# Longer runs of expert weights per partition, in eight slots of 2 MB

## What was changed

Weight rows are dealt to the partitions in adjacent groups: two gate and up rows (2 x 8 KB) or four down rows (4 x 4 KB) lie behind each other in one partition, so each partition receives one run of 16 KB. A slot is 2 MB wide and there are eight; a pair takes 12 loads in place of 24. To match, hidden features and gate-up results are put into partitions with a stride of 2 or 4 columns, in the transposes and in two copies of ScalarE; the router weights, the gain and the biases follow. The last load of each expert is split in halves of 1 MB (it was halves of 512 KB).

```diff
@@ -61,9 +61,14 @@
 
 SLOT = 2048
 NSLOT = 8
-ESLOT = 16
 MIX_LOADS = 24
-PAIR_LOADS = 24
+GU_ROWS = 2
+DN_ROWS = 2 * GU_ROWS
+EWIDTH = GU_ROWS * 2 * D
+ESLOT = 2 * NSLOT * SLOT // EWIDTH
+GU_LOADS = CH // GU_ROWS
+DN_LOADS = CH // DN_ROWS
+PAIR_LOADS = 2 * (GU_LOADS + DN_LOADS)
 UNROLL = 2
 TURNS = PAIRS // UNROLL
 USES = UNROLL * PAIR_LOADS // ESLOT
...
@@ -363,25 +370,26 @@
 
         def gate_up_done(eng, turn, u, e):
 
-            k = PAIR_LOADS * u + 8 * e + 7
-            eng.wait_ge(slot_used[place(k)], turn * USES + (k // ESLOT + 1))
+            k = PAIR_LOADS * u + GU_LOADS * e + GU_LOADS - 1
+            eng.wait_ge(wide_used[k % ESLOT], turn * USES + (k // ESLOT + 1))
 
         def down_done(eng, turn, u):
 
             k = PAIR_LOADS * u + PAIR_LOADS - 1
-            eng.wait_ge(slot_used[place(k)], turn * USES + (k // ESLOT + 1))
+            eng.wait_ge(wide_used[k % ESLOT], turn * USES + (k // ESLOT + 1))
+
+        def strided(row, c, j):
+
+            return row.rearrange("q (b p j) -> q b j p", p=P, j=j)[:, c // j, c % j, :]
 
         def slot(n):
 
             return ring[:, (n % NSLOT) * SLOT:(n % NSLOT + 1) * SLOT]
 
-        def place(k):
-
-            return (k + NSLOT) % ESLOT
-
         def eslot(k):
-            n = place(k)
-            return ring[:, n * SLOT:(n + 1) * SLOT] if n < NSLOT else more[:, (n - NSLOT) * SLOT:(n - NSLOT + 1) * SLOT]
+
+            home, n = divmod(k % ESLOT, ESLOT // 2)
+            return (ring if home else more)[:, n * EWIDTH:(n + 1) * EWIDTH]
 
 
         w_in_v = w_in[0].rearrange("(c p) n -> p c n", p=P)
...
@@ -433,31 +441,36 @@
 
                 u, k = divmod(kk, PAIR_LOADS)
                 pair = j * (2 * UNROLL) + 2 * u
-                if k < 16:
-                    src = w_gu[0, bass.ds(pair + k // 8, 1), (k % 8) * P:(k % 8 + 1) * P, :]
-                    sp.dma_start(eslot(kk), src.rearrange("e p n -> p (e n)")).then_inc(slot_loaded[place(kk)], 16)
-                elif k < PAIR_LOADS - 2:
-                    r = 2 * P * ((k - 16) // 2)
-                    src = w_dn[0, bass.ds(pair + k % 2, 1), r:r + 2 * P, :]
-                    sp.dma_start(eslot(kk).rearrange("p (k n) -> p k n", k=2),
-                                 src.rearrange("e (k p) n -> p (e k) n", p=P)).then_inc(slot_loaded[place(kk)], 16)
-                elif k == PAIR_LOADS - 2:
-
-                    for half in range(2):
-                        for e in range(2):
-                            r = (CH - 2 + half) * P
-                            sp.dma_start(eslot(kk + e)[:, half * D:(half + 1) * D],
-                                         w_dn[0, bass.ds(pair + e, 1), r:r + P, :].rearrange("e p n -> p (e n)")
-                                         ).then_inc(last_half[e] if half else slot_loaded[place(kk + e)], 16)
+                n = kk % ESLOT
+                if k < 2 * GU_LOADS:
+                    r = (k % GU_LOADS) * GU_ROWS * P
+                    src = w_gu[0, bass.ds(pair + k // GU_LOADS, 1), r:r + GU_ROWS * P, :]
+                    sp.dma_start(eslot(kk), src.rearrange("e (p j) n -> p (e j n)", j=GU_ROWS)
+                                 ).then_inc(wide_loaded[n], 16)
+                    return
+                i, e = divmod(k - 2 * GU_LOADS, 2)
+                rows = w_dn[0, bass.ds(pair + e, 1), i * DN_ROWS * P:(i + 1) * DN_ROWS * P, :].rearrange(
+                    "e (p j) n -> p (e j n)", j=DN_ROWS)
+                if i < DN_LOADS - 1:
+                    sp.dma_start(eslot(kk), rows).then_inc(wide_loaded[n], 16)
+                else:
+                    half = EWIDTH // 2
+                    sp.dma_start(eslot(kk)[:, 0:half], rows[:, 0:half]).then_inc(wide_loaded[n], 16)
+                    if e == 1:
+                        expert_tails(pair, kk)
+
+            def expert_tails(pair, kk):
+
+                half = EWIDTH // 2
+                for e in range(2):
+                    rows = w_dn[0, bass.ds(pair + e, 1), D - DN_ROWS * P:D, :].rearrange(
+                        "e (p j) n -> p (e j n)", j=DN_ROWS)
+                    sp.dma_start(eslot(kk - 1 + e)[:, half:EWIDTH], rows[:, half:EWIDTH]).then_inc(last_half[e], 16)
 
             def rest_of_turn(turn, j):
                 for kk in range(ESLOT, UNROLL * PAIR_LOADS):
 
-                    sp.wait_ge(slot_used[place(kk)], turn * USES + kk // ESLOT)
-                    if kk % PAIR_LOADS == PAIR_LOADS - 2:
-                        continue
-                    if kk % PAIR_LOADS == PAIR_LOADS - 1:
-                        kk -= 1
+                    sp.wait_ge(wide_used[kk % ESLOT], turn * USES + kk // ESLOT)
                     expert_load(j, kk)
 
             def whole_pass(turn0):
...
@@ -465,19 +478,21 @@
                 with sp.Fori(0, TURNS - 1) as j:
                     rest_of_turn(turn0 + j, j)
                     for kk in range(ESLOT):
-                        sp.wait_ge(slot_used[place(kk)], (turn0 + j) * USES + USES)
+                        sp.wait_ge(wide_used[kk], (turn0 + j) * USES + USES)
                         expert_load(j + 1, kk)
                 rest_of_turn(turn0 + (TURNS - 1), TURNS - 1)
 
             sp.wait_ge(s_pv, len(ITEMS) // 2)
             for kk in range(ESLOT):
-                if place(kk) < NSLOT:
-
-                    job = LAST_READ[MIX_LOADS - NSLOT + place(kk)]
-                    if job is None:
-                        sp.wait_ge(s_half, 1)
-                    else:
-                        wait_filled(sp, job)
+                if kk >= ESLOT // 2:
+
+                    per = EWIDTH // SLOT
+                    for n in range(per * (kk - ESLOT // 2), per * (kk - ESLOT // 2 + 1)):
+                        job = LAST_READ[MIX_LOADS - NSLOT + n]
+                        if job is None:
+                            sp.wait_ge(s_half, 1)
+                        else:
+                            wait_filled(sp, job)
                 expert_load(0, kk)
             whole_pass(0)
 
...
@@ -512,8 +527,8 @@
                            w_uv[0].rearrange("h r v -> r h v")).then_inc(s_mixw, 16)
             pool.dma_start(wq[:, :, 0:768], w_uq[0].rearrange("(c p) n -> p c n", p=P)).then_inc(s_mixw, 16)
             pool.dma_start(wq[:, :, 768:1024], w_qidx[0].rearrange("(c p) n -> p c n", p=P)).then_inc(s_mixw, 16)
-            pool.dma_start(wr[:].rearrange("p (c e) -> p c e", c=CH),
-                           w_router[0].rearrange("(c p) e -> p c e", p=P)).then_inc(s_wr, 16)
+            pool.dma_start(wr[:].rearrange("p (b n) -> p b n", b=GU_LOADS),
+                           w_router[0].rearrange("(b p j) e -> p b (j e)", p=P, j=GU_ROWS)).then_inc(s_wr, 16)
 
             for t in range(2):
                 for n in range(2):
...
@@ -651,8 +667,9 @@
                 sc.wait_ge(s_hms, t + 1)
                 sc.activation(st[:, 22 + t:23 + t], st[:, 22 + t:23 + t], ACT.Sqrt).then_inc(s_hsd, 1)
                 sc.wait_ge(s_hri, t + 1)
-                sc.activation(hs[:, t, :], h1[:, t * D:(t + 1) * D], ACT.Copy,
-                              scale=st[:, 22 + t:23 + t]).then_inc(s_hs, 1)
+                sc.activation(hs[:, t, :].rearrange("q (b j p) -> q b j p", p=P, j=GU_ROWS),
+                              h1[:, t * D:(t + 1) * D].rearrange("q (b p j) -> q b j p", p=P, j=GU_ROWS),
+                              ACT.Copy, scale=st[:, 22 + t:23 + t]).then_inc(s_hs, 1)
 
             sc.dma_start(bdn, b_dn[0]).then_inc(s_bdn, 16)
             sc.dma_start(gfin, norm_final_g.rearrange("(a n) -> a n", a=1).broadcast_to([P, D])).then_inc(s_gfin, 16)
...
@@ -676,7 +693,10 @@
                         sc.activation(pickgT, bank[0][:, 0:2 * P], ACT.Copy).then_inc(s_pgt, 1)
                         for e in range(2):
                             gate_up_done(sc, turn, u, e)
-                            sc.activation(gl[:, e, :], banks(2 + 2 * e, 4 + 2 * e), ACT.Copy).then_inc(s_gl, 1)
+                            sc.activation(gl[:, e, :].rearrange("q (b j p) -> q b j p", p=P, j=DN_ROWS),
+                                          banks(2 + 2 * e, 4 + 2 * e)
+                                          .rearrange("q (b p j) -> q b j p", p=P, j=DN_ROWS),
+                                          ACT.Copy).then_inc(s_gl, 1)
                             sc.wait_ge(s_glu, g * 2 + (e + 1))
                             sc.activation(sg[:, e, :], glu[:, e, :], ACT.Sigmoid, scale=1.702).then_inc(s_sig, 1)
                         sc.wait_ge(s_dn0, g + 1)
...
@@ -1097,7 +1119,7 @@
                 pe.wait_ge(slot_loaded[n % NSLOT], 16 * (n // NSLOT + 1))
 
             def used(last, n):
-                last.then_inc(slot_used[place(n)], 1)
+                last.then_inc(wide_used[n % ESLOT], 1)
 
             def win(n, width=256):
                 return slot(n)[:, 0:CH * width].rearrange("p (c n) -> p c n", c=CH)
...
@@ -1404,7 +1431,7 @@
                 wait_emptied(pe, ("out", t, n))
                 for c in range(4):
```

(58 more changed lines are left out.)

## The program it belongs to

```python
h = h + mix[:, :T]
hn = rms_norm(h, norm_ffn_g[l]).reshape(B * T, D)
h = h + moe_ffn(hn, ...)
# moe_ffn: per block of one expert's tokens
gu = xb @ w_gate_up[e] + b_gate_up[e]          # w_gate_up: 32 x 1024 x 2048
x_glu, x_lin = gu[:, :D_EXPERT], gu[:, D_EXPERT:]
x_glu = jnp.minimum(x_glu, SWIGLU_LIMIT)
x_lin = jnp.clip(x_lin, -SWIGLU_LIMIT, SWIGLU_LIMIT)
act = x_glu * jax.nn.sigmoid(SWIGLU_ALPHA * x_glu) * (x_lin + 1)
yb = act @ w_down[e] + b_down[e]               # w_down: 32 x 1024 x 1024
```

## The kernel as it stood

| | before |
|---|---|
| time, median of 3 runs | 1213.9 us (1212.64 to 1214.19) |
| span of the profiled execution | 1211.7 us |
| TensorE matmul busy | 1131.7 us, 93% |
| bytes moved | 433.55 MB, mean 358 GB/s |
| DMA packets | 93306, of them 60480 under 8 KB and 24272 under 2 KB |
| DMA rate, slices of 30 us from 303 us to 1181 us | 412 to 420 GB/s |
| DMA rate, 230 to 270 us | 131 to 197 GB/s |
| one gate and up load, issue to landing, median | 22.4 us (arena), 21.9 us (ring) |
| longest wait of SyncE's queue for a slot, 400 to 1100 us | 11.4 us |

### Its profile

The page is one execution under the profiler, slowest core; times in us unless marked ns, Lnnn a source line. Parts: engine busy times, 40 slices in busy tenths (PEclk is TensorE's granted clock), DMA queues, the critical chain, the costliest instruction groups (busy, mean ns, idle before and its releaser), DMA issues.

```text
span 1211.7 us, 14339 instructions
## 1 busy us (share of the span) xinstructions
PE 1131.7 (93%) x5508; PEld 527.8 (44%) x5508; DVE 292.5 (24%) x726; ACT 215.0 (18%) x354; POOL 14.3 (1%) x27
## 2 busy tenths in 40 slices
PE   6999999999999999999999999989899989899986
PEld 4877788664343433343434233323333333333332
DVE  2237443241121212212212121212121212121213
ACT  1436773031011000100111011001100110011001
POOL 3010000000000000000000000000000000000000
PEclk8999999999999999999999999999999999999999
DMA  9823225849999999999999999999999999999995
GB/s 280 249 70 105 91 84 197 334 163 412 419 415 420 416 419 416 419 416 419 416 419 416 419 416 419 416 419 417 418 417 418 418 418 418 417 418 417 418 418 215
DMA packets 93306, 433.55 MB, mean 358 GB/s; under 512 B 7726, under 2 KB 24272, under 8 KB 60480
## 3 DMA queue, kind: packets, MB, share of 16 engines
q1 hardware_dynamic: 92048, 429.99, 88.2%
q0 software_dynamic: 960, 2.30, 0.8%
q10 hardware_dynamic: 272, 0.93, 0.3%
HBM read 432.13 MB, written 1.05 MB: 358 GB/s over the span
## 4 chain that ended last, share of the span: by engine, by line
PE 46%; SPq 43%; DMA 4%; DVE 4%; issue 3%; ACT 0%; DVEq 0%
SPq L438 20%; SPq L442 17%; PE psum L1535 14%; PE psum L1565 9%; SPq L449 5%; PE psum L1376 4%; PE psum L1178 2%; PE psum L1356 2%; PE psum L1394 2%; DMA arena<-in_w_gate_up 2%; PE psum L1576 2%; DMA ring<-in_w_in 2%; PE psum L1425 1%; PE psum L1340 1%; PE psum L1512 1%
## 5 line engine op out<-in xcount | busy, mean ns | idle before, releaser
L1535 PE MATMUL psum<-arena 128*64 128x512 f32 x1024 | 232.7, 598 | 12.6 <-DMA arena<-in_w_gate_up 12.6
L1535 PE MATMUL psum<-ring,arena 128*64 128x512 f32 x1024 | 232.6, 598 | 11.6 <-DMA ring<-in_w_gate_up 11.6
L1054 DVE TENSOR_TENSOR arena<-psum,biasT 128x512 f32<-128x512 f32 x64 | 44.0, 688 | 439.9 <-PE psum L1512 439.9
L1535 PEld LDWEIGHTS psum<-arena 128*64 128x64 f32 x1024 | 68.4, 137 | 162.9 <-issue 123.8
L1535 PEld LDWEIGHTS psum<-ring,arena 128*64 128x64 f32 x1024 | 68.4, 136 | 162.2 <-issue 125.1
L1565 PE MATMUL psum<-ring,arena 128*64 128x512 f32 x512 | 119.5, 623 | 17.3 <-DVE arena L1065 17.3
L1565 PE MATMUL psum<-arena 128*64 128x512 f32 x512 | 115.0, 608 | 17.3 <-DVE arena L1065 17.3
L937 DVE TENSOR_TENSOR h<-h,psum 128x1024 f32<-128x1024 f32 x32 | 39.1, 1222 | 256.6 <-PE psum L1576 256.6
L679 ACT ACTIVATE arena<-psum 128x1024 f32<-128x1024 f32 x32 | 32.8, 1025 | 351.4 <-PE psum L1535 351.4
L1565 PEld LDWEIGHTS psum<-ring,arena 128*64 128x64 f32 x512 | 39.3, 143 | 91.9 <-issue 90.4
L1565 PEld LDWEIGHTS psum<-arena 128*64 128x64 f32 x512 | 38.7, 140 | 88.0 <-issue 87.8
(11 more groups left out here) (222 smaller groups left out, 786.3 us busy)
## 6 DMA issues: line engine op xcount, KB each, us to landing
arena<-in_w_gate_up SPq DMA_DIRECT2D x128, 1024.0 KB, 22.4
ring<-in_w_gate_up SPq DMA_DIRECT2D x128, 1024.0 KB, 21.9
arena<-in_w_down SPq DMA_DIRECT2D x48, 1024.0 KB, 22.4
ring<-in_w_down SPq DMA_DIRECT2D x48, 1024.0 KB, 21.8
arena<-in_w_down SPq DMA_DIRECT2D x32, 512.0 KB, 15.8
ring<-in_w_down SPq DMA_DIRECT2D x32, 512.0 KB, 16.1
ring<-in_w_in SPq DMA_DIRECT2D x14, 1024.0 KB, 8.6
ring<-in_w_out SPq DMA_DIRECT2D x4, 1024.0 KB, 5.0
```

The source lines that it names most:

```text
L1054: return v.tensor_tensor(dst.rearrange("p (m j) -> p m j", m=8), src, bias[:, m:m + 8, bass.ds(pair + e, 1)].broadcast_to([P, 8, CAP]), AL ...
L1535: ins = mm(bank[2 + 2 * e + n][h * CAP:(h + 1) * CAP, :], xg[:, c, e * CAP:(e + 1) * CAP], eslot(base + k)[:, h * D + n * 512:h * D + (n + ...
```

## Timing with the edit

The edit saved 1.2% of the run time.

| | before | after |
|---|---|---|
| median of 4 runs | 1214.05 us (1212.64 to 1214.43) | 1200.36 us (1198.11 to 1200.82) |
| ratio after to before | | 0.9883 (95% interval 0.9869 to 0.9897) |
| span of the profiled execution | 1211.7 us | 1196.1 us (its own time 1198.11 us) |
| DMA packets | 93306 | 53360 |
| DMA rate, 350 to 1120 us | 418 GB/s | 427 GB/s |

What follows compares the result with a forecast made beforehand. The expert weight stream (402.7 MB from about 272 us) was taken to set the pace. The sum 1213.9 - 23 + 4 gave about 1195 us, or 1207 without gain beyond 8 KB; 1197 us was taken, range 1188 to 1210.

Steps and rivals of the forecast that it cites:

- The rate: Weight stream: a line through 160 ns (4 KB) and 311 ns (8 KB) gives 612 ns, 428 GB/s at 16 KB.
- The gross gain of 23 us: Weight stream after 272 us: 13 us from down weights, 10 us from gate and up weights, all reaching the end.
- its down part (13 us): 128 MB of down weights, from 410 GB/s in 4 KB runs to 428 GB/s in 16 KB runs, gain 13 us.
- The costs of 2 MB steps: Coarser slots at the start and behind the last gate and up load: 4 us added in the sum.
- The one chunk more after the last gate and up load: End of gate-up: the last load leaves two chunks of matmuls behind it instead of one, about 1.9 us.
- Filling the ring: Start of the weight stream: filling the slots in 2 MB steps may lose 1 to 2 us.
- the case that runs beyond 8 KB gain nothing: Weight stream: if runs longer than 8 KB bring no further rate, the kernel ends at 1207 us.
- The queue runs dry: DMA queue between gate-up and down: should not run dry, 14 us slot wait against 22 us from issue to landing.
- The strongest way to a slower kernel: Coarser slots dry the DMA queue 2 us in each of 16 pairs: 32 us against 18 gained, near 1228 us.
- The floor of TensorE: Expert pairs: TensorE's own pace estimated at 55 to 57 us a pair, below the stream's forecast 58.8 us.

## Afterwards

### Why the prediction was right, and which term was off

The forecast was 1197 us (1188 to 1210) and faster with a chance of 0.87; the kernel takes 1200.4 us. Before the change it took 1214.05 us.

**The main cause.** The weight stream bounds the expert stage, and each contiguous run costs about 9.5 ns of an engine's time beyond its bytes. The change cuts the runs of a pair from 256 to 112 for each engine; 144 x 9.5 ns is 1.37 us, and the pair went from 60.23 to 58.88 us. Undoing only the run length, with the 2 MB slots and loads kept, gave 1217.3 us and 60.24 us a pair; lengthening only the down runs, in the old 1 MB slots, gave 1207.7 us and 59.79 us. So 16.9 us of gain (1217.3 to 1200.4; 16.2 us when each is set against its own runs of the kernel before) belong to the runs and none of it to larger loads. The Trainium skill, "DMA: Bandwidth & Descriptors", section "Bandwidth", gives the rule to batch DMAs to at least 1 MiB. The loads were at 1 MB already and queued behind each other, and doubling them with the same runs changed nothing in the rate (418 GB/s).

**The rate.** The forecast read 160 ns for a run of 4 KB and 311 ns for 8 KB from the windows, and drew a line to 612 ns and 428 GB/s at 16 KB, with a pair of 58.8 us. The packets took 163, 314 and 615 ns, the stream 427 GB/s, the pair 58.88 us. The line holds beyond 8 KB: taking only the gate and up weights back from 16 to 8 KB gave 59.48 us a pair and 1206.9 us.

**The gross gain of 23 us was too large.** This is the larger of the two terms that were off, in its down part (13 us). It gave all down weights the rate of 16 KB runs. But each expert's last load is split in two halves, and a half brings only two rows, 8 KB, to a partition; half of the down weights had runs of 8 KB. At 421 and not 428 GB/s, 64 MB take 2.5 us more. With that the gain is 20.5 us. The last down projection started at 1168.4 us with long runs and at 1189.0 us with short ones in the same slots, 20.6 us apart. The agreement is a little lucky: the first down projection was already 0.5 us apart (302.79 and 303.29 us), and with long runs the DMA queue lost about 0.9 us more where it ran short (see below). Removing the split brought the pair to 58.74 us, and the wait of 1.25 us that it had hidden came back: the median was 1199.1 us, which is not told apart from 1200.4 us.

**The costs of 2 MB steps, 4 us forecast.** The one chunk more after the last gate and up load was put at 1.9 us; the stretch from that load's first matmul to the down projection grew from 8.73 to 10.37 us, 1.6 us. Filling the ring was put at 1 to 2 us, and this is the part of the costs that was too small. Between 230 and 350 us the kernel with short runs in 2 MB slots moved 317 GB/s against 330 GB/s before, 1.56 MB or 3.7 us at 418 GB/s. Every kernel with 2 MB slots had 317 to 319 GB/s there, and the one with 1 MB slots and longer down runs had 327 GB/s. With short runs in the 2 MB slots the last down projection started 4.45 us later than before, which fits the two costs together (5.3 us), less a first pair that was 0.8 us earlier. With the gain put right (20.5 us) and the costs as measured (5.3 us), the forecast's own sum gives 1198.7 us, against 1200.4 us measured (runs of 1198.1 to 1200.8 us). As written the sum gave 1195; 1197 lies between it and the 1207 that the forecast gave for the case that runs beyond 8 KB gain nothing. That second figure was added up wrongly: down weights at 421 in place of 410 GB/s gain 8.2 us, which with the 4 us of costs comes to 1209.7 us.

**The queue runs dry.** The forecast held that it would not, since a wait of 14 us for a slot stays below the 22 us that a load takes from issue to landing. This step failed once, in the first pair: 377 and 257 GB/s in two windows of 5 us, with SyncE waiting up to 13.2 us for the first slot of down weights to be read. The miss is 2.6 us; with short runs in the same slots it was 1.6 us (423 and 283 GB/s). The 22 us were the median over the whole kernel before, and at this point a load lands sooner: the groups of loads issued between 270 and 310 us had medians of 8.1 to 13.4 us before the change and of 9.4 to 14.2 us after it, those issued between 350 and 1120 us after it 29 to 30 us. That fits what followed: from 350 us on SyncE waited up to 15.0 us, and the rate is 427 GB/s all the same. The strongest way to a slower kernel was this effect in each of 16 pairs, and it did not come about.

**The floor of TensorE**, its pace when the weights are always there, was put at 55 to 57 us a pair. The first seven pairs of the changed kernel, which ran on the lead of the slots, took 55.6 to 57.4 us, 56.6 us in the mean, and in the steady part the stream still sets the pace at 58.9 us, so the faster stream reached the end.

**What is left.** The profiled spans differ by 15.6 us. From the first to the last down projection the kernel before took 880.4 us and the changed kernel 865.6 us: 14.8 us. Another 1.3 us were there before the first down projection (302.79 against 304.12 us), and the last down projection gave back 0.6 us, 15.65 us against 15.03 us. The 1.3 us are not shown to be the change's: with the last load unsplit, and the same code ahead of it, that point came at 305.34 us. The medians differ by only 13.7 us: the profiled execution of the changed kernel was the fastest of its four, 2.2 us under their median. The early start is one way in which an execution can be ahead; what made the other three longer wasn't traced and stays open.

### What to carry to other kernels

Where the DMA engines are full, count runs and not only bytes: the fixed cost of a contiguous run still counts at 4 and 8 KB, and a contraction may take its rows in any order, so adjacent rows can go to one partition for the price of a strided copy. Read the rate separately for stretches with different run lengths; two of them give a line that foretells the next, but count the runs of every load, split ones too. Larger slots are the price and not the gain: they cost at the filling of the ring and behind the last load (2.6 us in the medians, with short runs in them), and longer runs in the old slots took 7.1 of the 13.7 us without that price.

### What the runs showed of the hardware

A DMA packet from HBM takes about 13 ns plus 150.4 ns for each 4 KB, the same line from 4 to 16 KB (163, 314 and 615 ns). In the time of a saturated stream only 9.5 ns of those 13 are felt. The Trainium skill, "DMA: Bandwidth & Descriptors", section "Why small descriptors are slow (HBM only)", names a fixed overhead for every packet, and the straight line bears out that there is one; that the 13 ns are that overhead is not shown. Cutting the runs of a pair from 256 to 112 was worth 2% of the stream's rate (418 to 427 GB/s).

The down projection of 64 matmuls took 13.95 us in some pairs and 15.65 us in others of the same kernel, with the same data flow. In the changed kernel's last pair (windows of 3 us) the granted clock was 0.79 and then 0.64, just after TensorE had stood idle for 2.08 us before its down projection:

```profile
1167.00:1170.00 3.00, 1.62 (x6) 0.62 (x8) 2.50 (x4) 0.00 (x0) 0.00 (x0) 0.79 1.00 418
1170.00:1173.00 3.00, 3.00 (x12) 0.82 (x10) 0.00 (x0) 0.00 (x0) 0.00 (x0) 0.64 1.03 429
...
1170.00:1171.00 1.00, 1.00 (x6) 0.29 (x4) 0.00 (x0) 0.00 (x0) 0.00 (x0) 0.50 1.04 434
```

The first two are means over windows in which the clock stood at 2.4 GHz for one part and 1.2 GHz for the other: windows of 1 us read 0.50 from 1169 to 1172 us, and 1.00 on both sides, with one mixed window (0.88 and 0.91) between. The down projection at 1050.63 us had the same 2.08 us of idle time ahead of it, kept a clock of 1.00 and took 13.95 us; what decides between the two is not shown. In the steady part such a fall costs nothing, since the stream sets the pace; in the last pair it costs 1.7 us of the time.
